# Round zero of a diffusion layer: another order of the projections, the modulation pieces and the convolution taps

**Trace summary.** How to read it: one execution, slowest core, us unless ns; L and a number is a source line. 1 busy time by engine, 2 the same in 40 slices (tenths; PEclk the granted TensorE clock), 3 DMA queues, 4 the chain that set the end, 5 groups by cost and what they waited for, 6 DMA issues and landing times.

```text
span 1710.1 us, 20992 instructions
## 1 busy us (share of the span) xinstructions
PE 1637.5 (96%) x7914; PEld 1160.5 (68%) x7914; DVE 1398.8 (82%) x1323; ACT 1103.3 (65%) x855; POOL 169.9 (10%) x126
## 2 busy tenths in 40 slices
PE   5999989999999589999999999999999999999996
PEld 1788988888887456666666666666666666666664
DVE  2589999974345589899889898998898989989987
ACT  5255565535123367777777777777778777777775
POOL 2001101000000000010111211202101101012010
PEclk9999999999999789999999999999999999999998
DMA  9832111223233699999999999999999999999994
GB/s 380 332 110 79 65 40 50 74 75 89 80 132 134 268 367 370 392 364 384 386 369 382 380 377 388 357 391 388 373 382 382 374 391 363 384 387 371 377 387 147
DMA packets 142613, 492.59 MB, mean 288 GB/s; under 512 B 11305, under 2 KB 23753, under 8 KB 139504
## 3 DMA queue, kind: packets, MB, share of 16 engines
q1 hardware_dynamic: 137280, 475.75, 73.8%
q0 software_dynamic: 3824, 11.09, 2.9%
q10 hardware_dynamic: 1472, 5.25, 0.8%
HBM read 478.91 MB, written 13.16 MB: 288 GB/s over the span
## 4 chain that ended last, share of the span: by engine, by line
PE 80%; DVE 2%; ACT 1%; DMA 0%; issue 0%; POOLq 0%; POOL 0%; DVEq 0%
PE ps L2008 61%; PE ps L1820 13%; PE ps L1881 2%; PE ps L1933 1%; PE ps L1986 1%; PE ps L1919 1%; PE ps L1980 0%; DVE ring L1639 0%; DMA ya<-xn_dram,idx_t 0%; PE ps L1754 0%; PE ps L1833 0%; DVE idx L1513 0%; DMA ring<-in_w_out 0%; DVE best L1506 0%; DVE lg L1516 0%
## 5 line engine op out<-in xcount | busy, mean ns | idle before, releaser
L1557 DVE TENSOR_TENSOR ring_lo<-ring,w_hi 128x2048 fp32r<-128x2048 f32 x384 | 872.0, 2289 | 108.9 <-ACT w_hi L992 107.3
L992 ACT ACTIVATE w_hi<-ring 128x2048 fp32r<-128x2048 f32 x384 | 734.9, 1918 | 258.6 <-PE ps L2008 258.4
L2008 PE MATMUL ps<-w_hi,xe_hi 128*80 128x512 f32 x1024 | 402.9, 393 | 2.1 <-DVE xe_lo L1621 2.1
L2008 PE MATMUL ps<-ring_lo,xe_hi 128*80 128x512 f32 x1024 | 402.4, 393 | 0.0
L2008 PE MATMUL ps<-w_hi,xe_lo 128*80 128x512 f32 x1024 | 400.3, 391 | 0.0
L2008 PEld LDWEIGHTS ps<-w_hi,xe_hi 128*80 128x80 f32 x1024 | 151.7, 148 | 85.6 <-issue 2.7
L2008 PEld LDWEIGHTS ps<-w_hi,xe_lo 128*80 128x80 f32 x1024 | 151.6, 148 | 84.2 <-issue 0.4
L2008 PEld LDWEIGHTS ps<-ring_lo,xe_hi 128*80 128x80 f32 x1024 | 151.7, 148 | 81.5 <-issue 0.4
L2008 PE MATMUL ps<-w_hi,h_hi 128*80 128x512 f32 x512 | 203.1, 397 | 0.0
L2008 PE MATMUL ps<-w_hi,h_lo 128*80 128x512 f32 x512 | 201.1, 393 | 0.0
L2008 PE MATMUL ps<-ring_lo,h_hi 128*80 128x512 f32 x512 | 201.1, 393 | 0.0
(11 more groups left out here) (285 smaller groups left out, 1950.1 us busy)
## 6 DMA issues: line engine op xcount, KB each, us to landing
ring<-in_w_e SPq DMA_DIRECT2D x192, 2048.0 KB, 9.7
ring<-in_w_mod SPq DMA_DIRECT2D x24, 1024.0 KB, 14.9
ring<-in_w_in SPq DMA_DIRECT2D x12, 1024.0 KB, 5.1
ring<-in_w_in SPq DMA_DIRECT2D x16, 512.0 KB, 3.6
xr<-in_x_sample SPq DMA_DIRECT2D x8, 512.0 KB, 5.3
ring<-in_w_rnn_out SPq DMA_DIRECT2D x8, 512.0 KB, 3.7
ring<-in_w_conv_out SPq DMA_DIRECT2D x8, 512.0 KB, 3.7
ring<-in_w_out SPq DMA_DIRECT2D x8, 512.0 KB, 4.0
```

What stands on the lines that cost most here:

```text
L992: eng.activation(w_hi[m % 2][:, 2 * half:2 * half + 2, :], chunk(m)[:, 2 * half:2 * half + 2, :], ACT.Copy).then_inc(unit_hi, 1)
L1557: eng.tensor_tensor(w_lo(m)[:, 2 * half:2 * half + 2, :], w, w_hi[m % 2][:, 2 * half:2 * half + 2, :].bitcast(F32), ALU.subtract)\
L2008: ins = eng.matmul(ps[0:CAP, bank + b, :], x[:, k0 + kk, :], w[:, kk, 512 * b:512 * b + 512], start=first and kk == 0 and n == 0, stop=las ...
```

**Starting point.**

| what | value |
|---|---|
| time, median of 3 runs | 1713.43 us (1711.86 to 1714.54) |
| the profiled execution, own time | 1711.92 us |
| span of its profile | 1710.1 us |
| mean granted TensorE clock, share of full speed | 0.984 |
| TensorE busy | 1637.5 us (96%) |
| VectorE busy | 1398.8 us (82%) |
| ScalarE busy | 1103.3 us (65%) |
| DMA rate in the first 43 us slice of the span | 380 GB/s |

**Task.**

```python
mod = silu(c) @ w_mod + b_mod                       # 1024 x 6144
sh1, sc1, g1, sh2, sc2, g2 = split(mod, 6)
u = rmsnorm(x, norm1_g) * (1 + sc1) + sh1
xr, xv, xg, ga, gb = split(u @ w_in)                # 1024 channels each
xc  = depthwise conv of width 4 over xr             # recurrent branch
h   = gated linear scans over xc, forward and backward
y_b = silu(layernorm(depthwise conv of width 31 over xv * sigmoid(xg)))
merged = sigmoid(ga) * (y_a @ w_rnn_out) + sigmoid(gb) * (y_b @ w_conv_out)
x = x + g1 * (merged @ w_out)
x = x + g2 * ec_moe(rmsnorm(x, norm2_g) * (1 + sc2) + sh2)   # 16 experts
```

**Change tried.** TensorE makes both value tiles first, all parts with `u_hi` ahead of all parts with `u_lo`, and the modulation pieces from 8 on come behind them. Then follow the gate and the recurrent product of tile zero and after them those of tile one, with pieces between. VectorE does all 44 taps and the short convolution of tile zero, and only then multiplies value and gate of tile one. The pieces from 8 on take five buffers instead of seven, and the third weight tile of round zero is loaded after piece 12.

```diff
-MOD_TURN_BANKS = (7, 7, 5)
-MOD_BUF = [n % 7 for n in range(14)] + [n % 5 for n in range(10)]
+MOD_TURN_BANKS = (7, 5, 5)
+MOD_BUF = [n % 7 for n in range(8)] + [(n - 7) % 5 for n in range(8, 24)]
...
-            for n in range(KD, 2 * KD):
+            for n in range(KD, KD + 5):
                 load_mod(n)
             load_a(0, 2)
-            for n in range(2 * KD, 3 * KD):
+            for n in range(KD + 5, 3 * KD):
                 load_mod(n)
...
             u_prompt(0)
+            u_high(0)
             u_prompt(1)
-            u_high(0)
...
             a_high(0, 2, first=True)
-            copy_mod(1)
             gate_branch(0, 0)
-            gate_branch(0, 1)
             eng.wait_ge(consts_ready, 4)
             copy_xr(0, 0)
             first_tap(0, 0, first=True)
+            copy_mod(1)
+            gate_branch(0, 1)
             copy_mod(2)
...
             u_sample(0)
             a_low(0, 0)
-            u_low(0)
             u_sample(1)
             u_sample(2)
-            u_low(1)
             u_sample(3)
-            u_low(2)
-            u_low(3)
+            for j in range(4):
+                u_low(j)
             a_low(0, 1)
...
             a_low(0, 2)
-            mod_columns(1)
...
-                head = 0
                 start_of(0)
                 if i == 0:
-                    head = 16
-                    for n in range(head):
+                    for n in range(len(ranges)):
                         tap(n, 0)
+                    short_conv(0, 0)
                     glu_of(0, 1)
+                    mod_columns(1)
                     eng.wait_ge(glu_ready, 2)
                 start_of(1)
...
+                for n in range(len(ranges)):
+                    if i == 0:
+                        if n == 30:
                             mod_columns(2)
                             modulated(a2, 4, C_N2)
+                        if n == 36:
+                            short_conv(0, 1)
+                        if n == 40:
+                            next_low(0, False, 0, ())
...
+                    tap(n, 1)
...
+                if i == 0:
+                    next_low(0, False, 1, ())
...
-            def halves_around(n, piece):
-
-                channel_products(0, n, k0=0, k1=4)
+            def first_products(x, parts, j):
+
+                for t in range(2):
+                    for k in (2 * j, 2 * j + 1):
+                        for h in range(2):
+                            for w in parts:
+                                ins = eng.matmul(ps[:, 2 * t + h, 0:HALF], w[:, k, P * t:P * t + P], x[:, k, HALF * h:HALF * h + HALF],
+                                                 start=k == 0 and w is parts[0] and x is u_hi, stop=k == KD - 1 and x is u_lo)
+                    if x is u_lo and j == 3:
+                        ins.then_inc(xv_done, 1)
+
+            value_hi, value_lo = a_hi[0], a_lo[:, 0, :, :]
+            eng.wait_ge(cols_ready, 1)
+            eng.wait_ge(a_split, 1)
+            for j in range(4):
+                eng.wait_ge(u_hi_ready, j + 1)
+                first_products(u_hi, (value_hi, value_lo), j)
+            for j in range(4):
+                eng.wait_ge(u_split, j + 1)
+                first_products(u_lo, (value_hi,), j)
+            for piece in (8, 9, 10):
                 mod_products(piece)
-                channel_products(0, n, k0=4, k1=KD)
...
+            channel_products(0, 2)
+            mod_products(11)
+            mod_products(12)
+            channel_products(0, 4)
+            for piece in (13, 14, 15):
+                mod_products(piece)
+            eng.wait_ge(mod_row_ready, 2)
             channel_products(0, 3, k0=0, k1=4)
             eng.wait_ge(xg_sig, 1)
-            mod_products(16)
-            mod_products(17)
+            mod_turn(1)
             channel_products(0, 3, k0=4, k1=KD)
...
+            for piece in (16, 17, 18, 19):
+                mod_products(piece)
+            channel_products(0, 5, k0=0, k1=2)
+            for piece in (20, 21, 22, 23):
+                mod_products(piece)
+            channel_products(0, 5, k0=2, k1=6)
             mod_turn(2)
-            channel_products(0, 5, k0=4, k1=KD)
+            channel_products(0, 5, k0=6, k1=KD)
             eng.wait_ge(modc_ready, 3)
```

More of the change, by code:

```diff
@@ L1217, in tap @@
                     behind[t, stream] = step.n
-                head = 0
                 start_of(0)
                 if i == 0:
-                    head = 16
-                    for n in range(head):
+                    for n in range(len(ranges)):
                         tap(n, 0)
+                    short_conv(0, 0)
                     glu_of(0, 1)
+                    mod_columns(1)
                     eng.wait_ge(glu_ready, 2)
                 start_of(1)
[L1228 to L1234, removed]
+                for n in range(len(ranges)):
+                    if i == 0:
+                        if n == 30:
                             mod_columns(2)
                             modulated(a2, 4, C_N2)
[L1237 to L1242, removed]
+                        if n == 36:
+                            short_conv(0, 1)
+                        if n == 40:
+                            next_low(0, False, 0, ())
+                    else:
+                        if n == short_at:
+                            short_conv(i, 0)
+                        if n == short_at + 4:
+                            short_conv(i, 1)
+                            next_low(i, final, 0, (0, 1))
+                        if n == short_at + 20:
+                            next_low(i, final, 1, (2, 3))
+                        tap(n, 0)
+                    tap(n, 1)
                 step.wait()
@@ L1296, in _ @@
             glu_of(0, 0)
-            for i, short_at in enumerate((20, 10, 6, 4)):
+            for i, short_at in enumerate((None, 10, 6, 4)):
                 dve_channels(i, i == 3, short_at)
@@ L1715, in _, with channel_products @@
             mod_turn(0)
-            def channel_products(i, n, first=False, k0=0, k1=KD, gates=None):
+            def channel_products(i, n, k0=0, k1=KD, gates=None):
                 kind, t = n // 2, n % 2
@@ L1729, in channel_products @@
                 for k in range(k0, k1):
-                    if first and k % 2 == 0:
-                        eng.wait_ge(u_split, k // 2 + 1)
                     for h in range(2):
@@ L1756, in gate_products @@
                     ins.then_inc(gate_done, 1)
-            def halves_around(n, piece):
-                channel_products(0, n, k0=0, k1=4)
-                mod_products(piece)
-                channel_products(0, n, k0=4, k1=KD)
[L1764 to L1777, removed]
+            def first_products(x, parts, j):
[7 more added lines that the diff above has]
+                        ins.then_inc(xv_done, 1)
@@ L1778, in _ @@
+            mod_products(11)
[4 more added lines that the diff above has]
+            eng.wait_ge(mod_row_ready, 2)
             channel_products(0, 3, k0=0, k1=4)
             eng.wait_ge(xg_sig, 1)
-            mod_products(16)
-            mod_products(17)
+            mod_turn(1)
             channel_products(0, 3, k0=4, k1=KD)
-            mod_products(18)
-            mod_products(19)
-            channel_products(0, 4, k0=0, k1=4)
```

**Forecast.** TensorE was taken to bound round zero and VectorE the rounds from one on. The terms -0.9 + 0.7 + 2 gave about +1.8 us, hence 1715.0 us, range 1711.5 to 1719.0 us.

**Outcome.** The edit hardly moved the run time (+0.28%).

| what | before | after |
|---|---|---|
| time, median of 11 runs | 1713.46 us (1711.86 to 1715.03) | 1717.97 us (1716.49 to 1721.32) |
| ratio to before, 95% interval | | 1.0028 (1.002 to 1.0036) |
| the profiled execution, own time | 1711.92 us | 1717.74 us |
| span of its profile | 1710.1 us | 1715.9 us |
| mean granted TensorE clock | 0.984 | 0.982 |

The change makes the kernel slower by 4.5 us in the medians, about 0.3%. The engines do the same work; the loss lies between 91 and 103 us of the span, at the end of round zero. The stretches view of the kernel after (columns as in the earlier trace rows) answers to those rows: TensorE, which was busy for all of 74.0 to 103.1 us, is now idle for 4.31 us of 74 to 105 us, and its granted clock there is 0.89.

What follows compares the result with a forecast made beforehand.

Steps and rivals of the forecast that it cites:

- TensorE sets the pace in round zero: Round zero: TensorE, not VectorE, is the limit, busy for all of 74.0 to 103.1 us; VectorE has 5 us of slack.
- VectorE's head start dies: Round zero: VectorE's first value-gate product comes some 6 us earlier, but VectorE then waits for TensorE and ScalarE.
- whatever shifts the end of round zero shifts everything: From round one on VectorE is the limit (58.03 of 58.40 us), so a shift in round zero's end carries through.
- the start gains 0.4 us, and 0.5 us more as piece 9 is no longer waited for: TensorE's start in round zero: value product at 40.18 instead of 40.55 us, and no wait for piece 9; -0.9 us together.
- the copy of the second modulation row is waited for, about 0.7 us: Round zero: TensorE newly waits for this copy, a loss of about 0.7 us.
- piece 23 lands near 99 us, about 2 us after TensorE wants it: End of round zero: pieces 21 to 23 are issued about 88.3 to 90.4 us, so TensorE waits; +2 us.
- The case named as the strongest the other way: Clearly slower: late pieces and gate weights take nearer 14.9 us, TensorE waits some 5 us more, 1720 us; chance of slower 0.24.
- the time named for pieces that are in time, 1712.5 us: End of round zero: if the late modulation pieces were on time, the kernel would take 1712.5 us.

**Why the prediction was right in its mechanism and short in its size.**

The main cause: in the changed order the last two pieces of the modulation weights (22 and 23) reach TensorE late. It waits 3.6 us for them, and its granted clock falls to half meanwhile, which adds about 2.5 us to its work. With two more buffers for the pieces and every order of the change kept, the kernel took 1710.8 us instead of 1718.0 us; with the same two pieces made late in the kernel before, and nothing else changed, it took 1720.0 us instead of 1713.6 us.

- That TensorE sets the pace in round zero and VectorE's head start dies: right. VectorE's first product of value and gate came 7.2 us earlier (66.9 instead of 74.1 us), and with half of its taps in round zero left out as well, the time stayed at 1718.5 us. From the copy of TensorE's last product of the round to the first scan it was 33.4 us in all six kernels that were measured.
- That whatever shifts the end of round zero shifts everything: right for what could be followed. The first scan came 4.8 us later, and so did the first scan of round one.
- That the start gains 0.4 us, and 0.5 us more as piece 9 is no longer waited for: about right in size, and of no weight. TensorE waits 4.0 us at the start where it waited 4.7 us, so 0.7 us is gained.
- That the copy of the second modulation row is waited for, about 0.7 us: right, 0.7 us.
- That piece 23 lands near 99 us, about 2 us after TensorE wants it: this is the mis-sized term. The piece was there at 99.3 us, as said (issued at 89.1 instead of 90.4 us, and longer on its way), but TensorE was ready for it at about 94.7 us, not 97 us. The schedule put the pieces 1.05 us apart (88.3 to 90.4 us for two steps), where they stand 0.89 us apart in a row of four, and the whole row came earlier than scheduled. The waits for pieces 22 and 23 were 2.2 and 1.4 us, together 3.6 us instead of 2 us.
- What the sum left out: the clock. It was granted in full until TensorE stood idle for piece 22, at half from about 96 to 102.8 us, and then in full again. Pieces 22 and 23 took 1.93 us each, where a single piece at full clock takes 1.06 us, and the six matmuls behind them about 0.27 us each from start to start instead of 0.147 us: 1.7 + 0.7 = about 2.5 us. Not all of it is lost time: when the idle time was filled with matmuls whose results nobody reads, the two pieces took 1.06 us each, and the round's last product was copied 1.45 us sooner, counted from piece 20. The Trainium skill, page "TensorE: Matmul & The Clock Gate", section "Part 1: The HAM clock gate (the "warmup" mystery)", says that the chip gates the array's clock to half when it sees the array idle and gives it back after sustained work. This trace agrees, with 0.50 granted after 2.2 us of idle time and 1.00 again from 102.8 us.
- What the sum also left out: fewer changes between products and pieces, a gain. In the kernel before, a single piece between products costs about 0.3 us more than its share of a row, as TensorE's records show (0.24 and 0.25 us instead of 0.147 us from start to start at its two edges, and 1.00 us instead of 0.89 us for the piece). The pieces from 8 on stood in ten groups before and stand in five now: some 1.5 us less, by this estimate.

The sum with the measured terms, from the start of piece 7 (the last piece ahead of the changed order) to the copy of the last product of the round: -0.7 us at the start, +0.7 us for the row, +3.6 us for the late pieces, +2.5 us for the clock at the end, +0.9 us for the clock at the start of the round (half in both kernels: after, the first 20 matmuls cost 2.4 us more by it; before, pieces 8 and 9 took 1.93 and 1.75 us instead of 1.06 us, 1.6 us more) and -1.5 us for fewer changes come to 5.5 us. The traces show 74.99 us after and 69.18 us before, 5.8 us more. The medians differ by less, 4.5 us: the profiled execution of the change had reached piece 7 0.9 us earlier than that of the kernel before, so that the copy itself came 4.9 us later.

The time of 1718.0 us lies in the range of 1711.5 to 1719.0 us, and 0.3% is a small change, as forecast. But the point of 1715.0 us was 3 us too low, and it was that near by luck in part: the 1.5 us of fewer changes, which the forecast did not have, made up for some of the clock, which it did not have either. The case named as the strongest the other way, the late pieces with 1720 us, came in its mechanism but not in its price: it had some 5 us more of waiting, where there were 1.6 us more and the rest came by the clock. And the time named for pieces that are in time, 1712.5 us, does not follow from the forecast's own terms (1713.4 - 0.9 + 0.7 = 1713.2 us); measured with seven buffers, it was 1710.8 us.

What stays open: with the pieces in time the new order was 2.8 us faster than the kernel before, of which the traces show 1.8 us by the end of TensorE's last product. The estimate of 1.5 us for fewer changes would account for most of that; no run isolated it, and where the last 1.0 us lies is not shown. Nor was it tried to move the last pieces behind more of the last product, which would give five buffers more time.

**What to carry to other kernels.**

When loads share buffers, ask for every load how long it is from its issue (the last use of its buffer) to its own use, and not only whether the bandwidth suffices: here the last load's lead fell from 11 to 5.6 us, though it takes the same buffer as before, because the earlier piece that frees the buffer was put into a row of four and is used 5.7 us later. With seven buffers the lead was about 7 us (87.7 to 94.7 us) and TensorE did not wait. A wait on TensorE was paid twice here, by its length and by the clock behind it, so price both; the work that ran slowly between the two waits cost little more, since the second wait grew shorter by as much. And an engine that gets its work earlier gains nothing while the end of the round waits for another one; count the distance from that other engine's last result to the end before you move work.

**What the runs showed of the hardware.**

The fall of the clock comes after idle time, but not at a fixed moment of it. In the change it fell with piece 22, after 2.2 us of idle time. In the run with half the taps left out, piece 22 had waited 2.4 us and still ran at full speed (1.07 us); the clock fell in the wait for piece 23, which took 1.94 us:

```profile
96.48 1.07 PE L1671 MATMUL ps<-ring,silu_c 128*32 128x512 f32 x8 [2.41 <-DMA ring<-in_w_mod]
99.86 1.94 PE L1671 MATMUL ps<-ring,silu_c 128*32 128x512 f32 x8 [2.31 <-DMA ring<-in_w_mod]
```

The start of round zero, where the change and the run with seven buffers do the same work, shows it too. Idle from about 35.4 us, the change had 0.50 granted from 38 to past 44 us; with seven buffers, idle from about 36.7 us, the clock was full until past 40 us and half only until about 43.8 us. In both, TensorE stood idle for 3.99 us. Two stretches of TensorE in the change, then the same two with seven buffers (columns: us, PE busy (x), PEclk, DMA share, GB/s):

```profile
38.00:39.00 1.00, 0.00 (x0) 0.50 1.07 442
44.00:45.00 1.00, 1.00 (x6) 0.60 1.02 426
```

```profile
38.00:39.00 1.00, 0.00 (x0) 1.00 1.06 442
44.00:45.00 1.00, 1.00 (x9) 1.00 1.08 451
```

The work behind this idle time began with 20 slow matmuls in the change (about 0.27 us from start to start) and with 11 when the pieces had seven buffers, 16 when TensorE was kept busy later on, and 12 with half the taps, though no edit touches TensorE's work there. The same page and section of the Trainium skill call the number of slow matmuls at a kernel's start variable from run to run; these traces agree, for a start within a kernel. The slow matmuls cost 2.4 us in the change and 1.35 us with seven buffers, so two profiled executions of the same order differ by about 1 us from this alone, and a small gain is better counted from a point close to the edit.
